# A depthwise convolution of 31 taps on TensorE: full 128x128 weight blocks replaced by 32x32 tiles of the array

### Which function is being tuned?

```python
u = zglu + b_glu[i]                                  # (B, 2048, 1024)
u = u[..., :512] * sigmoid(u[..., 512:])
u = causal_dwconv(u, conv_w[i], conv_b[i])           # depthwise, 31 taps, 512 channels
u = silu(layernorm(u, ln_g[i], ln_b[i]))             # over the 512 channels
y_b = u @ w_br_b[i]
```

### Which lines change?

The array is used as 16 tiles of 32x32. The folded layout is another one: partition row group i (32 partitions: 4 positions x 8 channels) holds its own channels, and for one block of 4 groups and one shift L, 16 matmuls of 32x32 weights and 256 columns are issued, one for each tile (i, j). Row group i writes PSUM bank i, column group j the partitions 32j to 32j+31. In one mixer these are 4 blocks x 9 shifts x 16 tiles = 576 matmuls. The tap matrices have 288 columns for each of 16 groups in place of 1152. VectorE evicts 1024 columns at a time with the bias, and casts 1024 at a time; ScalarE squares from SBUF. The DMAs of the layout change go out by row group. The channel order is followed in the constants and in the rows of w_br_b.

```diff
+TR = 32
+NT = 128 // TR
+TC = TR // 4
-GFIRST = (2, 3, 4, 0, 1, 2, 3, 4, 5, 2)
+GFIRST = (0, 1, 2, 3, 0, 1, 2, 3, 5, 4)
...
-        def pe_conv(e, st, g):
-            b = 5 + g // 2 % 3
...
-            e.wait_ge(s_tap.h, s_tap.at((st, g)))
-            out = bank(b)[:, g % 2 * 256:g % 2 * 256 + 256]
-            group(e, out, [(tap[g][:, hs(L)], uf[:, g, 8 - L:264 - L]) for L in range(9)]).then_inc(s_conv.h, s_conv.tick((st, g)))
-            emptied[b] = s_zsq, (st, g)
+        def pe_conv(e, st, h):
+
+            e.wait_ge(s_halo.h, s_halo.at((st, "in", 2 * h + 1)))
+            e.wait_ge(s_fold[h].h, s_fold[h].at((st, 1)))
+            for b in range(8 * h // NT, 8 * (h + 1) // NT):
+                w = b // 2
+                banks = [4 + i if NT == 4 else 4 + w % 2 * 2 + i for i in range(NT)]
+                if b % 2 == 0:
+                    for k in banks:
+                        e.wait_ge(*last(k))
+                e.wait_ge(s_tap.h, s_tap.at((st, (b * NT + NT - 1) // 4)))
+                for L in range(9):
+                    for i in range(NT):
+                        for j in range(NT):
+                            m, ri, rj = b * NT + j, slice(i * TR, (i + 1) * TR), slice(j * TR, (j + 1) * TR)
+                            ins = e.matmul(bank(banks[i])[rj, b % 2 * 256:b % 2 * 256 + 256], tap[m][ri, L, :], uf[ri, m, 8 - L:264 - L],
+                                           start=L == 0, stop=L == 8)
+                if b % 2:
+                    ins.then_inc(s_conv.h, s_conv.tick((st, w)))
+                    for i, k in enumerate(banks):
+                        emptied[k] = s_z32, (st, 2 * w + i // 2 if NT == 4 else w)
...
             for i in range(2):
                 pe_gate(e, st, i)
-                for g in range(8 * i, 8 * i + 8):
-                    pe_conv(e, st, g)
+                pe_conv(e, st, i)
...
-        def act_conv(e, st, i):
...
-                e.activation(out=z32[g], in_=src, func=AF.Identity, bias=cvc(l, C_CB + g)).then_inc(s_z32.h, s_z32.tick((st, g)))
...
-                e.activation(out=zsq[g], in_=src, func=AF.Square, bias=cvc(l, C_CB + g)).then_inc(s_zsq.h, s_zsq.tick((st, g)))
+        def act_zsq(e, st, i):
+
+            e.wait_ge(s_z32.h, s_z32.at((st, i)))
+            if st[2] == 0:
+                e.wait_ge(s_halo.h, s_halo.at((st, "out", i // 2)))
+            e.activation(out=uf[:, 4 * i:4 * i + 4, 8:264], in_=z4[i], func=AF.Square).then_inc(s_zsq.h, s_zsq.tick((st, i)))
...
-            for i in range(4):
-                act_conv(e, st, i)
             act_gate1(e, st, 0)
-            act_conv(e, st, 4)
             act_log(e, st, 0)
-            act_conv(e, st, 5)
+            act_zsq(e, st, 0)
             act_decay(e, st, 0)
-            act_conv(e, st, 6)
-            act_conv(e, st, 7)
+            act_zsq(e, st, 1)
             act_gate1(e, st, 1)
+            act_zsq(e, st, 2)
+            act_zsq(e, st, 3)
             act_gate1(e, st, 2)
...
+            step = 4 if TR == 32 else 2
+            for m in range(4 * k, 4 * k + 4, step):
+                n = step * 36
+                ins = e.tensor_tensor(out=A(TAPS[m], n * TC).rearrange("p (k c) -> p k c", c=TC), in0=i4.unsqueeze(1).to_broadcast([128, n, TC]),
+                                      in1=wtap_sb[:, m * 36:m * 36 + n].unsqueeze(2).to_broadcast([128, n, TC]), op=ALU.mult)
...
+        def dve_z(e, st, i):
+
+            e.wait_ge(s_conv.h, s_conv.at((st, i // 2 if NT == 4 else i)))
+            e.tensor_tensor(out=z4[i], in0=pair(2 + i % 2).rearrange("p (g f) -> p g f", g=4),
+                            in1=cvc(st[0], C_CB + 4 * i, 4).unsqueeze(2).to_broadcast([128, 4, 256]), op=ALU.add).then_inc(s_z32.h, s_z32.tick((st, i)))
+
+        def dve_zb(e, st, i):
...
-            for i in range(4):
-                dve_conv(e, st, i)
             dve_gate1(e, st, 0)
-            dve_conv(e, st, 4)
+            if hf == 0:
+                dve_halo(e, st, 0)
+            dve_z(e, st, 0)
+            dve_z(e, st, 1)
             dve_log(e, st, 0)
-            for i in range(5, 8):
-                dve_conv(e, st, i)
-            e.wait_ge(s_conv.h, s_conv.at((st, 15)))
+            dve_zb(e, st, 0)
+            dve_zb(e, st, 1)
             dve_decay(e, st, 0)
+            if hf == 0:
+                dve_halo(e, st, 1)
             dve_gate1(e, st, 1)
+            for i in (2, 3):
+                dve_z(e, st, i)
+            for i in (2, 3):
+                dve_zb(e, st, i)
             dve_gate1(e, st, 2)
...
-                e.dma_start(out=scr_u[2 * i:2 * i + 2].rearrange("k p f -> p k f"), in_=u4[:, 2 * i:2 * i + 2, :]).then_inc(
-                    s_uout[i].h, s_uout[i].tick(st, 16))
...
-                for q in range(4):
-                    e.dma_start(out=uf[q * 32:q * 32 + 32, 8 * i:8 * i + 8, 8:264], in_=folded(scr_u, i, q)).then_inc(
-                        s_fold[i].h, s_fold[i].tick((st, q), 16))
+                for k in range(NT):
+                    e.dma_start(out=scr_u[i, k].rearrange("k q p f -> p k q f"), in_=u4[k * TR:k * TR + TR, 2 * i:2 * i + 2]).then_inc(
+                        s_uout[i].h, s_uout[i].tick((st, k), 16))
+                e.wait_ge(s_uout[i].h, s_uout[i].at((st, NT - 1)))
+                for k in range(2):
+                    e.dma_start(out=uf[:, 8 * i + 4 * k:8 * i + 4 * k + 4, 8:264], in_=scr_u[i, :, k].rearrange("i q (c m) f -> i (q c) (m f)", m=4)).then_inc(
+                        s_fold[i].h, s_fold[i].tick((st, k), 16))
```

More of the change, by code:

```diff
@@ L26, with out_block, channel_in, channel_out @@
 NSLOT = 5
+TR = 32
+NT = 128 // TR
+TC = TR // 4
+def out_block(z):
+    u, il, bh = z // 4, z % 4 // 2, z % 2
+    if NT == 4:
+        return (2 * (u // 2) + bh) * 4 + 2 * (u % 2) + il
+    return (2 * u + bh) * 2 + il
+def channel_in(i, c, m):
+    return m // 4 * 128 + i * 4 * TC + c * 4 + m % 4
+def channel_out(j, c, n):
+    return channel_in(n % NT, c, n // NT * NT + j)
 class Sem:
@@ L123, in build_nc @@
     scr_rs = [nc.dram_tensor("scr_rs%d" % i, [1, T], F32, kind="Internal").ap() for i in range(NHALF)]
-    scr_u, scr_v = (nc.dram_tensor("scr_%s" % n, [4, 128, 1024], BF16, kind="Internal").ap() for n in "uv")
+    scr_u, scr_v = (nc.dram_tensor("scr_%s" % n, [2, NT, 2, 4, 4 * TC, 256], BF16, kind="Internal").ap() for n in "uv")
     outT = nc.dram_tensor("outT", [D, SEQ], F32, kind="ExternalOutput").ap()
@@ L153, in build_nc @@
         pss = [es.enter_context(nc.psum_tensor("ps%d" % i, [128, 1024], F32)) for i in range(4)]
-        ident, bd, i4 = cb_sb[:, 0:128], cb_sb[:, 128:256], cb_sb[:, 256:288]
+        ident, bd, i4 = cb_sb[:, 0:128], cb_sb[:, 128:256], cb_sb[:, 256:256 + TC]
         ones, mask, smask, S32 = ones_sb[:], mask_sb[:], smask_sb[:], S32_sb[:]
@@ L214, in build_nc @@
         sgt = [A(i * 2048, 512, F32) for i in range(2)]
-        tap = [A((43008 if g < 8 else 24576) + g % 8 * 2304, 1152) for g in range(16)]
+        TAPS = [39936 + m * 576 for m in range(16)]
+        tap = [A(TAPS[m], 9 * TR).rearrange("p (k c) -> p k c", k=9) for m in range(16)]
         u = [A(61440 + cc * 2048, T).rearrange("p (q f) -> p q f", q=4) for cc in range(4)]
-        u4 = ar[:, 61440 // 2:61440 // 2 + 4096].rearrange("p (c f) -> p c f", c=4)
+        u4 = ar[:, 61440 // 2:61440 // 2 + 4096].rearrange("p (c q f) -> p c q f", c=4, q=4)
         uf = ar[:, 69632 // 2:69632 // 2 + 16 * 264].rearrange("p (g f) -> p g f", g=16)
@@ L221, in build_nc @@
         zb = [A(61440 + g * 512, 256) for g in range(16)]
-        zb4 = [A(61440 + i * 1024, 512).rearrange("p (g f) -> p g f", g=2) for i in range(8)]
+        zb4 = [A(61440 + i * 2048, T).rearrange("p (g f) -> p g f", g=4) for i in range(4)]
         zsq = [uf[:, g, 8:264] for g in range(16)]
@@ L225, in build_nc @@
         ucf = ar[:, 65536 // 2:65536 // 2 + 4096].rearrange("p (g f) -> p g f", g=16)
-        ucs4 = ar[:, 8192 // 2:8192 // 2 + 4096].rearrange("p (c f) -> p c f", c=4)
         ucs = ar[:, 8192 // 2:8192 // 2 + 4096].rearrange("p (c q f) -> p c q f", c=4, q=4)
@@ L482, in pe_glu @@
                     w_used[key] = s_, (st, cc, t)
-        def pe_conv(e, st, g):
-            b = 5 + g // 2 % 3
[L486 to L491, removed]
-            e.wait_ge(s_tap.h, s_tap.at((st, g)))
-            out = bank(b)[:, g % 2 * 256:g % 2 * 256 + 256]
-            group(e, out, [(tap[g][:, hs(L)], uf[:, g, 8 - L:264 - L]) for L in range(9)]).then_inc(s_conv.h, s_conv.tick((st, g)))
-            emptied[b] = s_zsq, (st, g)
+        def pe_conv(e, st, h):
[18 more added lines that the diff above has]
+                        emptied[k] = s_z32, (st, 2 * w + i // 2 if NT == 4 else w)
         def pe_stat(e, st):
             e.wait_ge(*last(7))
-            for i in range(8):
+            for i in range(4):
                 e.wait_ge(s_zb.h, s_zb.at((st, i)))
-                for g in (2 * i, 2 * i + 1):
+                for g in range(4 * i, 4 * i + 4):
```

(87 more changed lines are left out.)

### What did one profiled run look like?

The page is one execution under the profiler, slowest core; times in us unless marked ns, Lnnn a source line. Parts: engine busy times, 40 slices in busy tenths (PEclk is TensorE's granted clock), DMA queues, the critical chain, the costliest instruction groups (busy, mean ns, idle before and its releaser), DMA issues.

```text
span 2134.8 us, 30604 instructions; the slowest of 8 cores (2126.6 to 2134.8 us)
## 1 busy us (share of the span) xinstructions
PE 2009.3 (94%) x10224; PEld 948.9 (44%) x10224; DVE 1410.8 (66%) x1859; ACT 1151.8 (54%) x1504; POOL 113.2 (5%) x182
## 2 busy tenths in 40 slices
PE   5989999899999999999899899998999999999995
PEld 2534445344444444444355444544444444444442
DVE  6476484666799359944775656567479952987276
ACT  2576437662777157722447653476357732875055
POOL 0000000000000000000000000000000000000005
PEclk9999999999999999999999999999999999999997
DMA  9454442434334363255453533424343245424434
GB/s 186 86 123 105 79 94 56 99 63 89 70 70 78 63 119 75 46 92 100 76 104 60 99 70 69 90 64 75 79 93 75 47 80 113 89 54 78 86 70 158
DMA packets 56782, 182.83 MB, mean 86 GB/s; under 512 B 5132, under 2 KB 22328, under 8 KB 44856
## 3 DMA queue, kind: packets, MB, share of 16 engines
q0 software_dynamic: 23408, 140.89, 36.8%
q1 hardware_dynamic: 33224, 39.98, 6.3%
HBM read 304.91 MB, written 16.82 MB: 151 GB/s over the span
## 4 chain that ended last, share of the span: by engine, by line
PE 78%; DVE 9%; ACT 6%; issue 4%; DMA 2%; SPq 0%; DVEq 0%; ACTq 0%; POOLq 0%
PE ps L638 28%; PE ps L353 21%; PE ps L658 14%; PE ps L609 5%; PE ps L479 4%; PE ps L686 2%; DVE arena L1175 1%; ACT L812 1%; DVE arena L1242 1%; DVE arena L1281 1%; ACT L855 1%; PE ps L729 1%; DVE arena L1410 1%; DVE arena L1085 1%; DVE arena L1254 1%
## 5 line engine op out<-in xcount | busy, mean ns | idle before, releaser
L638 PE MATMUL ps<-h_sb,ws_sb 128*128 128x512 bf16 x2816 | 609.1, 379 | 0.0
L1395 DVE SCALAR_TENSOR_TENSOR arena<-arena,cv_sb 128x1024 f32<-128x1024 bf16 x352 | 433.2, 1281 | 41.0 <-ACT arena L1001 38.3
L353 PE MATMUL ps<-h_sb,ws_sb 128*128 128x512 bf16 x1792 | 419.0, 386 | 30.6 <-DVE arena L1291 13.4
L638 PEld LDWEIGHTS ps<-h_sb,ws_sb 128*128 128x128 bf16 x2816 | 275.2, 98 | 332.2 <-issue 1.2
L658 PE MATMUL ps<-arena,ws_sb 128*128 128x512 bf16 x1408 | 305.2, 379 | 0.0
L760 ACT ACTIVATE arena<-x_sb 128x1024 bf16<-128x1024 f32 x88 | 92.9, 1055 | 363.9 <-DVE x_sb L1402 257.4
L353 PEld LDWEIGHTS ps<-h_sb,ws_sb 128*128 128x128 bf16 x1792 | 174.1, 99 | 238.2 <-issue 49.4
L996 ACT ACTIVATE arena<-ps 128x1024 bf16<-128x1024 f32 x176 | 180.3, 1024 | 121.5 <-PE ps L638 118.2
L1001 ACT ACTIVATE arena<-ps,cv_sb 128x1024 f32<-128x1024 f32 x176 | 211.8, 1203 | 6.7 <-DVE arena L1371 6.6
L658 PEld LDWEIGHTS ps<-arena,ws_sb 128*128 128x128 bf16 x1408 | 137.5, 98 | 166.0 <-issue 0.8
L1473 POOL DMA_DIRECT2D ws_sb<-wpk x152 | 80.5, 533 | 1908.2 <-PE ps L353 736.8
(11 more groups left out here) (146 smaller groups left out, 1979.5 us busy)
## 6 DMA issues: line engine op xcount, KB each, us to landing
ws_sb<-wpk POOLq DMA_DIRECT2D x92, 1024.0 KB, 9.8
ws_sb<-wpk POOLq DMA_DIRECT2D x32, 704.0 KB, 7.4
ws_sb<-wpk POOLq DMA_DIRECT2D x16, 768.0 KB, 8.3
x_sb<-xT SPq DMA_DIRECT2D x32, 256.0 KB, 9.9
outT<-arena SPq DMA_DIRECT2D x32, 256.0 KB, 2.7
ws_sb<-wpk POOLq DMA_DIRECT2D x12, 512.0 KB, 6.5
arena<-scr_rs SPq DMA_DIRECT2D x11, 512.0 KB, 3.8
scr_u<-arena SPq DMA_DIRECT2D x8, 512.0 KB, 6.5
```

What stands on the lines that cost most here:

```text
L353: ins = e.matmul(out, w_, r_, start=i == 0, stop=i == len(pairs) - 1)
L638: ins = e.matmul(bank(2 * p + t), wv[:, kc, hs(ji)], hh[kc][t], start=kc == 0, stop=kc == 7)
L1395: e.scalar_tensor_tensor(out=ac, in0=z[:, k:k + T], scalar=cvc(l, C_FW + (gv * 22 + j) * 3 + k), in1=ac, op0=ALU.mult, op1=ALU.add).then_i ...
```

### How fast was the old version?

| | before |
|---|---|
| time, median of 3 runs | 2135.97 us (2132.82 to 2139.83) |
| profiled execution, slowest core | 2134.8 us (cores 2126.6 to 2134.8) |
| mean granted TensorE clock | 0.980 on that core |
| PE busy | 2009.3 us (94%), 10224 matmuls |
| PE weight loads busy | 948.9 us (44%), 10224 |
| DVE busy | 1410.8 us (66%), 1859 instructions |
| ACT busy | 1151.8 us (54%), 1504 instructions |
| DMA | 56782 packets, 182.83 MB |

### Faster or slower?

New time over old: 1.0221, so slower.

The changed kernel takes 2185.76 us (median) against 2136.13 us: 1.0221 times as long, 95% interval 1.0195 to 1.0247. It is slower, by some 47 us. (A median is that of all executions, while the ratio and the 47 us leave out the one of four that took 2393.83 us, in a slower state of the chip.) The cores of its profiled execution, which before lay within 8 us of each other, are now 45 us apart.

What follows compares the result with a forecast made beforehand. It took TensorE to bound the kernel at the convolution (64.4 us), with ScalarE the limit for a few microseconds right behind. Sum: 2136 - 35 (TensorE) - 3 (tap matrices) + 10 (gate waits) = 2108 us, range 2088 to 2132 us.

Steps and rivals of the forecast that it cites:

- TensorE saves 35 us: Convolution matmuls: 144 packs of 16 tile matmuls at 200 ns, 29 us in place of 64.4 us, 35 us off TensorE.
- No idle time before the convolution: Before the convolution matmuls: TensorE has no idle time there in the old kernel, taken as the starting point.
- 3 us from the tap matrices: Tap matrices on VectorE: 64 to 16 instructions, 65 us less; projections wait less for L1254, 3 us won.
- 10 us given back at the gate projections: Gate projections: TensorE arrives sooner and waits more there for ScalarE and VectorE, 10 us added.
- ScalarE is lighter as reckoned: ScalarE: loses 61 us of evictions, gains 16 squares of about 17 us, 44 us lighter, 11 us per mixer.
- The strongest way to the slower side: Convolution issue: 35 ns a pair, 560 ns a pack, 16 us more on TensorE, near 2146 us; chance of slower 0.10.

Runs made afterwards that it cites:

- run 115: Not a follow-up run: "run" is a verb here; 64x64 tile packs of four follow each other 115 ns apart at full clock (36 in 4.14 us).

### Why was the prediction wrong?

The prediction was 2108 us, within 2088 to 2132, faster; the kernel takes 2185.76 us, 1.0221 times the time before. The main cause is that two of the rewritten DMAs use only a quarter of the DMA engines, so that the convolution's result comes back late: TensorE waits 60.1 us for it on the slowest core, and 31 of the 47 us lost return when that one store is split.

**The main cause was in no term of the sum: the DMAs of the layout change.** The sum had TensorE, VectorE and ScalarE, and nothing for the DMAs that the diff rewrites. Where the text ahead says that these DMAs go out by row group, that holds for the store of u and the load of the result alone; the load of the folded u and the store of the result take all four row groups in one DMA. The store of the normalised convolution result was made from 4 DMAs over 32 partitions each into 2 DMAs whose DRAM pattern begins with the 4 row groups. While it runs, the mean busy share of the 16 DMA engines is about a quarter (0.25 to 0.29, 97 to 111 GB/s, against 0.53 to 0.77 and 117 to 193 GB/s before). SyncE waits 60.7 us for the eight stores in place of 15.1. The load back is thereby issued only 0.1 to 3.1 us ahead of 3 MB of weights, where it had been 6.4 to 6.9 us. In 12 of 32 cases (8 cores, 4 mixers) the lead is 0.1 to 0.2 us, and there TensorE waits 16.1 to 26.4 us before the product with w_br_b; on the slowest core this comes to 60.1 us. With the store alone split into four DMAs of one row group each, the wait is gone and the kernel takes 2154.85 us, so that 31 of the 47 us are recovered. What remains lost lies at the convolution: there TensorE still has 29.7 us of stops between its matmuls and 29.0 us of waits for the folded u, more than the 31 us that its matmuls save. With tiles of 64x64 and the DMAs as in the changed kernel the pattern begins with 2; the share is then 0.13, the wait of SyncE 95.9 us and the time 2255.09 us (one execution). The Trainium skill states the rule in "DMA: Bandwidth & Descriptors", section "Why a DMA increments its semaphore by 16 and not by 1": the engines of a DMA are the largest number up to 16 that divides the size of the slowest dimension on both of its sides. The traces agree: a share near 4/16 (0.25) with a first dimension of 4, near 2/16 (0.13) with 2, and above a half (0.56 with the store split) with 32.

**"TensorE saves 35 us" was right as busy time and wrong as elapsed time.** The estimate was 200 ns a pack, 29 us; measured were 32.1 us for 144 packs, 223 ns. But 28.7 us of gaps lie between the matmuls, so that the convolution takes 60.8 us without its first waits, 3.6 us less than the 64.4 before. TensorE goes through the tile matmuls faster than its instructions come: it stops after first runs of 126 to 212 matmuls, and once stopped, after 127 or 128 more, which are 254 to 256 instructions, about one packet of 16.4 KB of the instruction queue. All 12 stops of the slowest core end 1.2 to 1.5 us after such a packet has landed, so the wait is one for instructions. The prediction did consider what a pair of weight load and matmul costs to issue, put it at 28 ns at most, and took 35 ns as the danger. (Its own figures, 0.62 us less 273 ns over the 15 steps of the burst, give 23 ns.) A pair in fact costs 11 ns within a run at full clock (198 in 2.17 us), and it is this speed that makes the fetch visible. With the store of the result and the load of u split by row group, 32x32 tiles had 27.6 us of gaps and took 2147.07 us; tiles of 64x64, with half as many instructions, had 6.1 us and took 2119.91 us. The Trainium skill, "Runtime: NRT & Kernel Launch", section "Instruction fetch mechanics", says that instructions are refilled in blocks of 16 KiB, 256 of them. The size agrees with the 16.4 KB of a packet. The same section of the Trainium skill says that the fetch is hidden, because dispatch is slower than the fill; that does not hold for these runs of tile matmuls, with 28.7 us of stops.

**"No idle time before the convolution" was carried over and no longer held.** TensorE now waits 24.8 us for the folded u, each time before the first half of a mixer's convolution. The load of u also has a first dimension of 4. Splitting it as well as the store of the result took the wait from 29.0 to 18.3 us and the time from 2154.85 to 2147.07 us; the rest of the wait stayed.

**"3 us from the tap matrices" about held.** VectorE's time for building them fell from 84.0 to 21.6 us, and the 4.5 us that projections had waited for VectorE's GLU products are no longer among the waits.

**"10 us given back at the gate projections" had the wrong sign.** TensorE was to wait more for ScalarE and VectorE there. Its waits for ScalarE's evictions of these projections fell instead, from 27.9 us (18.7 for the values, L817, and 9.2 for the output gates, L807) to 18.9 us (the values alone). Its wait for VectorE where the branch's result is multiplied in (L1291 before, L1318 after) fell from 13.4 to 7.6 us, but that was only hidden by the DMA wait: with the store of the result split it returned to 13.3 us. ScalarE is lighter as reckoned: its squares took 16.8 us, where 17 were estimated, and replace 61 us.

**The clock added a little.** While TensorE waits for the DMAs, its clock is granted at 0.50 (1.2 GHz); the cores' median went from 0.982 and 0.981 to 0.965 and 0.964. It follows the waits: with the store of the result split the medians were 0.967 and 0.968, and with 64x64 tiles and both DMAs split it was 0.976 to 0.986.

**The strongest way to the slower side was the wrong one.** It was an issue cost of 35 ns a pair, 81 us of convolution, 2146 us in all. The matmuls never cost that; the kernel became slower by way of data and instructions that came late. The range, 2088 to 2132 us, had no room for either.

What stays open: why the round trip of u is still longer with both DMAs split (more and smaller store packets, or more DMAs in series on one queue), and how the remaining 0.45% of 32x32 tiles with both split divides between u and the fetch of instructions.

### What carries over to other kernels?

When a diff changes a DMA's access pattern, read the outermost dimension on both sides and count DMA engines before anything on the compute engines is counted; then look at what else is in the queue when the transfer now starts, because a store that is 5 us late can put the load behind it among megabytes of weights. Where many small instructions replace few large ones, divide their bytes by the time in which the engine will run through them, and compare with what the instruction queue has to bring. Of two tilings, the finer one isn't the faster one by itself: here 64x64 tiles need 288 packs where 32x32 tiles need 144, but half the instructions, and with the DMAs split they beat the kernel before by 0.9%, while 32x32 tiles did not.

### What did the runs show of the hardware?

- A store of 512 KB in two DMAs whose pattern begins with 4 or 2 ran at a DMA share of about 0.25 and 0.13 (97 and 51 GB/s): 8.7 and 13.1 us from its issue to that of the load behind it, against 3.6 us in four DMAs with a first dimension of 32 (the run with the store split, 1448.52 to 1452.14 us).
- A load of 512 KB issued 0.1 to 0.2 us ahead of 3 MB of weights made TensorE wait 16.1 to 26.4 us; with a lead of 1.4 us or more it waited 0 to 1.2 us, once 8.0 us.
- The issues behind a narrow DMA can be slow: in the changed kernel the 4 stores of u right behind such a load took 2.2 to 8.6 us to issue (7.72 in the third mixer), and 2.0 to 2.8 us with both DMAs split (2.04 there), where the loads themselves, 8 in place of 2, took 5.1 to 6.4 us.
- TensorE runs 32x32 tile matmuls with their weight loads 11 ns apart at full clock (198 in 2.17 us) and 16 ns at the granted clock of 0.50 (126 in 1.97 us). After 126 to 212 of them it stops for 0.3 to 5.0 us, until a packet of instructions has landed; the stops came to 28.7 us in 2304 matmuls.
- 64x64 tile packs of four run 115 ns apart at full clock (36 in 4.14 us), close to the 112 ns of a single full matmul of the same columns.
